# A gated DeltaNet layer on eight cores: inverses by diagonal halves, whole tiles as chunks, a three-step state chain

## The chip, the cores and the metric

The kernel runs on the eight cores of one Trainium2 chip (trn2). There is no exchange between cores: each one computes its own share from its own inputs. The metric is the time of one execution on the slowest core, in microseconds (us). Before the change the median of three runs is 591.03 us (590.16 to 592.26). The profile shown here is of one more execution: 595.19 us, 593.4 us of it between the first and the last instruction on core 1, the slowest.

Engines by their short names: PE is TensorE (matmuls; PEld its weight loads), DVE is VectorE, ACT is ScalarE, POOL is GpSimd, SP is SyncE, whose queue issues every DMA here. PSUM has eight banks of 512 fp32 values for each of 128 partitions; only PE writes matmul results there.

## The reference

One inference step of a two-layer network on 512 latent tokens and, apart from them, 128 context tokens. Width 1024, four heads of 128. Layer 0 holds the part that the change touches, a bidirectional gated DeltaNet in chunks:

```python
gc = jnp.cumsum(_to_chunks(g), axis=-1)
decay = jnp.exp(jnp.where(tri, gc[..., :, None] - gc[..., None, :], -jnp.inf))
m = jnp.where(strict, jnp.einsum("bhncd,bhnsd->bhncs", kb, k) * decay, 0.0)
a = m + jnp.eye(CHUNK)
u = triangular_solve(a, vb); w = triangular_solve(a, kb * jnp.exp(gc)[..., None])

def step(s, inp):                       # over the chunks, s is 128 x 128 for each head
    v_new = u_i - w_i @ s
    o_i = qg_i @ s + attn_i @ v_new
    s = s * gl_i + kg_i.T @ v_new
```

The result does not depend on how long a chunk is. Beside it stand a short gated convolution, an output projection, a pooling mixer (layer 1), two gated feed-forward parts (width 2816) and, for each layer, six modulation vectors `silu(c) @ w_ada + b_ada`.

## The kernel before, in words

Seven cores take 128 tokens of the latent sequence each (neighbouring windows overlap by 64), the eighth the context. A core's own tile of 128 tokens needs the DeltaNet state that the other 384 tokens leave at its edges, forward from the left and backward from the right; so every core also computes keys, values and gates of three neighbour tiles (`OTHERS = 3`), but no queries.

There are five batches (`NBATCH`) of systems to invert, each of four heads: the own tile forward and backward (b = 0, 1) as chunks of 128 tokens, and three neighbour tiles (b = 2 to 4), each of which holds two chunks of 64. An inverse is built by levels: level l joins triangular blocks of 2^l tokens to blocks of twice the size. In one level, for each batch, POOL masks the system (`gsys = msys * lmask`, L1195), PE forms z = gsys·xsys (L689), ACT copies it to SBUF (L1012), PE forms dx = tsys·z (L689), DVE subtracts it from the inverse so far (`xsys`, L1478), PE transposes that (L555) and ACT copies the transpose (`tsys`, L1025). Own batches take seven levels (0 to 6), neighbours six (`batch_levels`).

Between levels the queues hold other work in a fixed order (`AFTER`): after level 0 the value products V1 and V2, after 1 V3, after 2 the value transposes vt and q, after 3 kq, qss and cg, after 4 hx and bg, after 5 gate. Their weights come through a ring of four slots (`mix_ring`, 1 MB a unit); a unit is loaded when its slot's last user is done. DVE also does the modulation: 96 row blocks (`ada`, L1279, 512 KB each) through a ring of four slots (`ada_ring`), and tables of counts (`ADA_LEVEL` and the others) say how many blocks DVE takes at which point of its queue. A block whose load has not landed stops DVE, with all that is queued behind it. SP issues ada blocks and mix units in one order (L464, L472); a load that must wait for its slot holds up all later ones.

After the levels: uw = inverse times right sides (L729, copied by ACT, L1036), the transition A (L738) and the offset B (L689) for each chunk of the neighbours, which DVE brings from PSUM into `amat` (L1503) and `bmat` (L1514, with POOL having put scaled start states there, L1177). Then the chain: `NPOS = 6` steps, in each of which both directions multiply their state by their A (PE, L689) and DVE adds `bmat` under a mask (`cur`, L1522). Steps in which a direction has no chunk are masked to the identity. Then the own tile: kS, qS, vn, o, Sn, the projection wo (its half of the short convolution, L757, fills waits on PE; the other, L805, follows), and the feed-forward parts (L822 to L848), whose weights (`ring`, L477) overlie the DeltaNet buffers, so that their first load waits for Sn.

## Time and profile before

| | before |
|---|---|
| median of three runs | 591.03 us |
| profiled execution (its span) | 595.19 us (593.4) |
| PE busy in the span | 499.1 us (84%) |
| DVE busy | 395.0 us (67%) |
| ACT, POOL busy | 231.6 us, 91.6 us |
| DMA | 146.14 MB, mean 246 GB/s |
| from 104 to 263 us | the levels |
| from 274 to 307 us | uw, A, B and the chain |
| from 344 us | the two feed-forward parts |

A busy share over the whole span mixes stages with different limits; the stages are told apart by the windows below. "Busy" on PE is the modelled end of pipelined matmuls. An fp32 matmul leaves two PEld and two PE records, a transpose one of each. Clock means TensorE's granted clock, as a share of 2.4 GHz.

### The profile page before, as it was taken

The numbers are of one execution on the slowest core, as the hardware profiler recorded it, in microseconds if no ns is written. First come the engines' busy times: TensorE is split into PE (matmuls) and PEld (weight loads), VectorE is DVE, ScalarE is ACT, GpSimd is POOL, SyncE is SP. The second block draws the span as 40 slices with busy tenths as digits, with TensorE's granted clock in tenths as the row PEclk, the third lists the DMA queues.
The fourth block names the chain that finished last, engine by engine and source line by source line (L and its number), as shares of the span: only waits on it lengthen the run. The fifth ranks groups of instructions, "written<-read, shape, count | busy, mean of one in ns | idle before, by whom it ended". The sixth has DMA issues, their size and how long they took to land.

```text
span 593.4 us, 6634 instructions; the slowest of 8 cores (584.4 to 593.4 us)
## 1 busy us (share of the span) xinstructions
PE 499.1 (84%) x2334; PEld 357.8 (60%) x2334; DVE 395.0 (67%) x662; ACT 231.6 (39%) x378; POOL 91.6 (15%) x73
## 2 busy tenths in 40 slices
PE   7267987693979969995989289999997689999995
PEld 2233347543779869954785177666663567666662
DVE  3554678987776868857997665766625755756533
ACT  4422156201234421231012666555617266564622
POOL 0000000430340729428100100101110000000000
PEclk9998997797989979997999679999999779999999
DMA  8999993438399988997077999999979319999900
GB/s 199 329 287 306 305 312 118 141 93 261 100 299 315 310 257 257 290 327 224 1 199 215 308 309 318 340 331 326 320 287 290 139 40 319 328 335 325 337 17 35
DMA packets 28118, 146.14 MB, mean 246 GB/s; under 512 B 3123, under 2 KB 3123, under 8 KB 17076
## 3 DMA queue, kind: packets, MB, share of 16 engines
q1 hardware_dynamic: 28086, 145.72, 77.3%
q8 instruction: 19, 0.31, 0.2%
q14 instruction: 13, 0.11, 0.1%
HBM read 144.66 MB, written 1.05 MB: 246 GB/s over the span
## 4 chain that ended last, share of the span: by engine, by line
PE 52%; DMA 22%; DVE 16%; issue 4%; ACT 4%; SPq 1%; DVEq 0%; ACTq 0%
DMA ada_ring<-in_w_rows 20%; PE ps L848 13%; PE ps L822 7%; PE ps L824 7%; PE ps L823 7%; DVE junk L1279 6%; PE ps L689 3%; PE ps L555 3%; PE ps L587 3%; PE ps L613 2%; DMA ring<-in_w_ffn 2%; PE ps L749 2%; PE ps L603 1%; PE ps L595 1%; DVE amat L1503 1%
## 5 line engine op out<-in xcount | busy, mean ns | idle before, releaser
L1279 DVE SCALAR_TENSOR_TENSOR junk<-ada_ring,cond 128x1024 bf16<-128x1024 f32 x96 | 127.6, 1330 | 52.7 <-DMA ada_ring<-in_w_rows 47.4
L1584 DVE TENSOR_TENSOR w_lo<-ring,w_hi 128x2048 fp32r<-128x2048 f32 x44 | 98.9, 2287 | 24.8 <-ACT w_hi L1077 24.8
L1077 ACT ACTIVATE w_hi<-ring 128x2048 fp32r<-128x2048 f32 x44 | 81.5, 1900 | 8.6 <-DVE junk L1279 5.1
L822 PE MATMUL ps<-w_hi,h_hi 128*128 128x512 f32 x176 | 77.1, 438 | 6.0 <-DVE h_lo L1602 6.0
L848 PE MATMUL ps<-ring,hid 128*128 128x512 f32 x176 | 78.8, 592 | 0.0
L824 PE MATMUL ps<-w_hi,h_lo 128*128 128x512 f32 x176 | 70.5, 400 | 0.0
L823 PE MATMUL ps<-w_lo,h_hi 128*128 128x512 f32 x176 | 70.4, 400 | 0.0
L1195 POOL TENSOR_TENSOR gsys<-msys,lmask 128x512 f32<-128x512 f32 x32 | 39.2, 1247 | 185.1 <-DVE msys L1414 111.0
L848 PEld LDWEIGHTS ps<-ring,hid 128*128 128x128 f32 x176 | 32.3, 190 | 35.4 <-issue 35.3
L1613 DVE SCALAR_TENSOR_TENSOR convd<-ps,cols,convd 128x127 f32<-128x127 f32 x44 | 13.3, 344 | 53.2 <-ACT convd L1129 53.2
L822 PEld LDWEIGHTS ps<-w_hi,h_hi 128*128 128x128 f32 x176 | 34.3, 195 | 17.8 <-issue 10.3
L587 PE MATMUL ps<-hT,mix_ring 128*128 128x512 f32 x64 | 31.9, 660 | 10.7 <-DMA mix_ring<-in_w_mix 7.7
L823 PEld LDWEIGHTS ps<-w_lo,h_hi 128*128 128x128 f32 x176 | 34.4, 195 | 10.1 <-issue 3.3
L824 PEld LDWEIGHTS ps<-w_hi,h_lo 128*128 128x128 f32 x176 | 34.2, 194 | 7.7
L1121 ACT ACTIVATE gusb<-ps 128x512 f32<-128x512 f32 x22 | 13.1, 596 | 65.0 <-PE ps L824 65.0
L689 PE MATMUL ps<-gsys,tsys 128*128 128x128 f32 x216 | 28.3, 296 | 9.3 <-ACT gsys L1012 9.3
L689 PEld LDWEIGHTS ps<-gsys,tsys 128*128 128x128 f32 x216 | 27.8, 212 | 9.5 <-ACT gsys L1012 9.5
L689 PE MATMUL ps<-xsys,gsys 128*128 128x128 f32 x216 | 26.2, 281 | 5.3 <-DVEq L1451 5.3
L587 PEld LDWEIGHTS ps<-hT,mix_ring 128*128 128x128 f32 x64 | 13.3, 212 | 28.2 <-issue 28.2
L689 PEld LDWEIGHTS ps<-xsys,gsys 128*128 128x128 f32 x216 | 25.7, 197 | 6.9 <-issue 6.9
L613 PE MATMUL ps<-hT,mix_ring 128*128 128x128 f32 x256 | 29.2, 275 | 0.0
L603 PE MATMUL ps<-hT,mix_ring 128*128 128x512 f32 x64 | 29.1, 612 | 0.0
(232 smaller groups left out, 702.8 us busy)
## 6 DMA issues: line engine op xcount, KB each, us to landing
ring<-in_w_ffn SPq DMA_DIRECT2D x67, 1024.0 KB, 9.7
ada_ring<-in_w_rows SPq DMA_DIRECT2D x96, 512.0 KB, 6.5
mix_ring<-in_w_mix SPq DMA_DIRECT2D x18, 1024.0 KB, 11.6
x_in<-in_x SPq DMA_DIRECT2D x3, 512.0 KB, 9.8
lmask<-in_lmask SPq DMA_DIRECT2D x1, 1024.0 KB, 14.8
const<-in_const SPq DMA_DIRECT2D x1, 640.0 KB, 15.8
x<-in_x SPq DMA_DIRECT2D x1, 512.0 KB, 5.3
state<-in_state SPq DMA_DIRECT2D x1, 512.0 KB, 12.6
```

The costliest lines, as they stand in the source:

```text
L587: last = nc.tensor.matmul(outs[h], w[:, k % 4, P * h:P * (h + 1)], hT[:, k], start=k == 0, stop=k == KD - 1)
L603: last = nc.tensor.matmul(out, w[k // 4][:, k % 4, P * h:P * (h + 1)], hT[:, k], start=k == 0, stop=k == KD - 1)
L613: last = nc.tensor.matmul(out[:, P * h:P * (h + 1)], w[k // 4][:, k % 4, P * h:P * (h + 1)], hT[:, k, 0:P], start=k == 0, stop=k == KD - 1)
L689: last = nc.tensor.matmul(out[:, P * h:P * (h + 1)], lhs[:, h], rhs[:, h], start=True, stop=True)
L822: nc.tensor.matmul(out, hi, w_high, start=first, stop=False)
L823: nc.tensor.matmul(out, hi, w_low, start=False, stop=False)
L824: return nc.tensor.matmul(out, lo, w_high, start=False, stop=stop)
L848: last = nc.tensor.matmul(out, hid[:, j % 3, f], w[:, f, 512 * i:512 * (i + 1)], start=j == 0 and f == 0, stop=j == GROUPS - 1 and f == 1)
L1077: nc.scalar.activation(w_hi[:, HI_ORDER[v % HI_SLOTS]], ring[:, i % FFN_SLOTS], ACT.Copy).then_inc(s_whi, 1)
L1195: nc.gpsimd.tensor_tensor(gsys[:, b], msys[:, b], every(lmask[:, mask_at(l, b)]), ALU.mult).then_inc(s_g, 1)
L1279: V.scalar_tensor_tensor(out=junk[:], in0=ada_ring[:, ada_n % ROW_SLOTS], scalar=1.0, in1=cond[:], op0=ALU.mult, op1=ALU.mult, accum_out=m ...
L1584: V.tensor_tensor(w_lo[:, i % FFN_SLOTS], ring[:, i % FFN_SLOTS], w_hi[:, HI_ORDER[v % HI_SLOTS]].bitcast(F32), ALU.subtract).then_inc(s_w ...
```

## The change

Three things. (1) The inverse is kept as two 64x64 diagonal halves for every batch, the upper on partitions 0 to 63, the lower on 64 to 127; a level's products are 64x64 matmuls, each half in its own quarter of the array (`by_halves`): eight for each batch in place of four, on 64 columns in place of 128. Transposes become matmuls against a 64x64 identity. POOL, ACT and DVE work on 256 columns in place of 512. Level 6, now for all five batches, joins the halves with `mcross`. POOL multiplies the decays by beta ahead of the systems; ACT copies the finished halves into `xsys` after level 5. (2) A neighbour tile whose two halves run in one direction is one chunk of 128 tokens: constants, masks and sums follow, and there are three positions in place of six. (3) The chain has three steps. PE starts each with the offset product B into the chain's bank and adds A·s to it there; ACT brings A from PSUM with the sign changed; POOL multiplies the state by its decay; DVE adds the two.

Counts move as well: `ADA_LEVEL`, `ADA_LAST` (6 blocks ahead of the chain), and of the short convolution's products two stand after qS, one after vn and five after Sn (before: three in the chain, one after vn, four after Sn).

```diff
-OWN_LEVELS, OTHER_LEVELS = 7, 6
+LEVELS = 7
+IN_HALF = LEVELS - 1
+HALF = P // 2
-ADA_KEYS, ADA_CONV, ADA_GATES, ADA_DECAY, ADA_GRAM, ADA_LEVEL = 6, 1, 1, 1, 4, (10, 9, 9, 9, 9, 6)
-ADA_LATE, ADA_CHAIN, ADA_OWN = 12, (1, 1, 1, 1, 1, 1), 3
+ADA_KEYS, ADA_CONV, ADA_GATES, ADA_DECAY, ADA_GRAM, ADA_LEVEL = 6, 1, 1, 1, 4, (8, 7, 10, 9, 12, 8)
+ADA_LAST, ADA_OWN = 6, 3
...
+            def by_halves(name, lhs, rhs, crossed=False):
+                out = begin(name)
+                for h in range(NH):
+                    for s in range(2):
+                        to, by = sides[s], sides[s ^ crossed]
+                        last = nc.tensor.matmul(out[to, HALF * h:HALF * (h + 1)], lhs[by, h], rhs[by, h] if rhs is not half_ident
+                                                else half_ident[by], start=True, stop=True)
+                end(name, last)
...
-                        products(("z", l, b), gsys[:, b], xsys[:, b])
+                    by_halves(("z", l, b), (gsys if l < LEVELS - 1 else mcross)[:, b], ysys[:, b], l == LEVELS - 1)
...
-                        products(("dx", l, b), tsys[:, b], gsys[:, b])
+                    by_halves(("dx", l, b), tsys[:, b], zsys[:, b])
...
-                            transposed(("t", l, b), [xsys[:, b, h] for h in range(NH)])
+                    by_halves(("t", l, b), (ysys if l else gsys)[:, b], half_ident)
...
-                for a in range(2):
-                    products(("B", i, a), kgz[:, i, a], uw[:, i, :, 0])
...
-            for j in range(NPOS):
+            for j in range(OTHERS):
                 for c in range(2):
-                    pos = j if c == 0 else NPOS - 1 - j
-                    pe.wait_ge(*emptied(("A", pos // 2, 1)))
+                    i, out = at(c, j), begin(("chain", c, j))
+                    for h in range(NH):
+                        nc.tensor.matmul(out[:, P * h:P * (h + 1)], kgz[:, i, c, h], uw[:, i, h, 0],
+                                         start=h == 0, stop=False, skip_group_check=True)
+                for c in range(2):
+                    i, out = at(c, j), bank_of(("chain", c, j))
+                    pe.wait_ge(*emptied(("A", i, 1)))
                     if j:
                         pe.wait_ge(*emptied(("chain", c, j - 1)))
                     s_in = state[:, c] if j == 0 else cur[:, c, j % 2]
-                    products(("chain", c, j), amat[:, pos // 2, :, pos % 2], s_in)
-                for _ in range((2, 1)[j] if j < 2 else 0):
-                    short_conv_out(*fill.pop(0))
+                    for h in range(NH):
+                        last = nc.tensor.matmul(out[:, P * h:P * (h + 1)], amat[:, i, h, c], s_in[:, h],
+                                                start=False, stop=h == NH - 1, skip_group_check=True)
+                    end(("chain", c, j), last)
...
+                    nc.scalar.activation(amat[:, i, 2 * j:2 * j + 2].rearrange("p h a e -> p (h a e)"), bank_of(("A", i, j)),
+                                         ACT.Copy, scale=-1.0).then_inc(read_sem(("A", i, j)), 1)
...
+                nc.gpsimd.tensor_tensor(xsys[:, b], xsys[:, b], along(beta5[:, b]), ALU.mult).then_inc(s_w, 1)
...
+                    nc.gpsimd.tensor_tensor(decayed[:, c], s_in, along(egl[:, i, c]), ALU.mult).then_inc(s_s0, 1)
...
-                    V.scalar_tensor_tensor(out=cur[:, c, (j + 1) % 2], in0=heads(ready(n)), scalar=chain_mask[:, 0, c, pos:pos + 1],
-                                           in1=bmat[c][:, pos], op0=ALU.mult, op1=ALU.add).then_inc(read_sem(n), 1)
-                ada(ADA_CHAIN[j])
+                    dve.wait_ge(s_s0, 2 * j + c + 1)
+                    V.tensor_tensor(cur[:, c, (j + 1) % 2], heads(ready(n)), decayed[:, c], ALU.add).then_inc(read_sem(n), 1)
```

PE's queue from the value products after level 0 to level 2, before (L603 are V1 and V2, then V3; z, dx and t follow in turn):

```order
L603 MATMUL ps<-hT,mix_ring 128x512 x16
L689 MATMUL ps<-xsys,gsys 128x128 x20
L689 MATMUL ps<-gsys,tsys 128x128 x20
L555 MATMUL ps<-const,xsys 128x128 x20
L603 MATMUL ps<-hT,mix_ring 128x512 x8
```

The same place now (`ysys` is the inverse by halves, `zsys` the copy of z):

```order
L606 MATMUL ps<-hT,mix_ring 128x512 x16
L703 MATMUL ps<-ysys,gsys 64x64 x40
L703 MATMUL ps<-zsys,tsys 64x64 x40
L703 MATMUL ps<-const,ysys 64x64 x40
L606 MATMUL ps<-hT,mix_ring 128x512 x8
```

Each step of a level has 40 small matmuls in place of 20; what stands between the levels is unmoved.

PE's queue from gate to the first steps of the chain, before:

```order
L622 MATMUL ps<-mix_ring,hT 128x512 x8
L689 MATMUL ps<-xsys,gsys 128x128 x8
L689 MATMUL ps<-gsys,tsys 128x128 x8
L729 MATMUL ps<-vbk,xsys 128x256 x12
L738 MATMUL ps<-kgz,uw 128x256 x4
L689 MATMUL ps<-uw,kgz 128x128 x8
...
L749 MATMUL ps<-diag,const 128x512 x2
L689 MATMUL ps<-state,amat 128x128 x8
L757 MATMUL ps<-mix_ring,yT 128x512 x2
L689 MATMUL ps<-cur,amat 128x128 x8
```

The same place now:

```order
L625 MATMUL ps<-mix_ring,hT 128x512 x8
L703 MATMUL ps<-ysys,mcross 64x64 x40
L703 MATMUL ps<-zsys,tsys 64x64 x40
L739 MATMUL ps<-vbk,xsys 128x256 x12
L748 MATMUL ps<-kgz,uw 128x256 x12
L757 MATMUL ps<-diag,const 128x512 x2
L778 MATMUL ps<-uw,kgz 128x128 x8
L787 MATMUL ps<-state,amat 128x128 x8
L778 MATMUL ps<-uw,kgz 128x128 x8
L787 MATMUL ps<-cur,amat 128x128 x8
```

The last level has five batches in place of two; the products B moved from behind each A into the chain, 8 ahead of each step's 8.

DVE's queue from level 5 to the chain now (L1521 the subtraction of level 5, L1309 ada blocks, L1495 to L1501 the gate, L1514 level 6, L1543 the chain); before, 6 blocks stood ahead of the gate, two subtractions behind it, and one block between any two of the six chain steps:

```order
L1521 TENSOR_TENSOR ysys<-ysys,ps 128x256 x5
L1309 SCALAR_TENSOR_TENSOR junk,mod<-ada_ring,cond 128x1024 x8
L1495 TENSOR_SCALAR xn<-xn 128x512
L1497 RECIPROCAL xn<-xn 128x512
L1499 TENSOR_TENSOR xn<-ps,xn 128x512
L1501 TENSOR_TENSOR xn<-xn,cols 128x512
L1514 TENSOR_SCALAR xsys<-ps 64x4x64 x10
L1531 TENSOR_TENSOR mod<-mod,cols 128x32
L1534 SCALAR_TENSOR_TENSOR fold<-mod,cols 128x8
L1309 SCALAR_TENSOR_TENSOR junk,mod<-ada_ring,cond 128x1024 x6
L1543 TENSOR_TENSOR cur<-ps,decayed 128x512 x6
```

The blocks that stood in the chain now stand ahead of it.

## Rows read from the trace of the kernel before

**Rows 1.** The page: share of the span by engine in the chain that ended last.
```profile
PE 52%; DMA 22%; DVE 16%; issue 4%; ACT 4%; SPq 1%; DVEq 0%; ACTq 0%
```

**Rows 2.** Windows: us, engines' busy us (x instructions), PEclk, DMA share, GB/s.
```profile
118.00:163.00 45.00, 35.68 (x155) 23.37 (x154) 35.34 (x60) 7.24 (x14) 12.25 (x10) 0.86 0.52 149
163.00:263.00 100.00, 90.25 (x723) 85.16 (x722) 74.10 (x125) 30.45 (x54) 43.35 (x31) 0.95 0.93 294
263.00:274.00 11.00, 2.67 (x13) 2.01 (x12) 10.69 (x12) 1.79 (x3) 10.86 (x10) 0.84 0.98 268
274.00:307.00 33.00, 31.25 (x192) 26.46 (x193) 28.67 (x61) 2.99 (x5) 7.71 (x8) 0.95 0.35 106
```

**Rows 3.** DVE's timeline: start us, us, the instruction; level 0's blocks, the gate.
```profile
124.86 1.21 DVE L1279 SCALAR_TENSOR_TENSOR junk<-ada_ring,cond 128x1024 bf16<-128x1024 f32 x1
...
142.31 1.22 DVE L1279 SCALAR_TENSOR_TENSOR junk<-ada_ring,cond 128x1024 bf16<-128x1024 f32 x1 [0.86 <-DMA ada_ring<-in_w_rows]
...
267.17 1.25 DVE L1458 TENSOR_SCALAR xn<-xn 128x512 f32<-128x512 f32 x1
...
273.18 1.28 DVE L1478 TENSOR_TENSOR xsys<-xsys,ps 128x512 f32<-128x512 f32 x2
```

**Rows 4.** PE's timeline: V1 and V2, a t, a z, both parts of uw.
```profile
118.23 14.98 PE L603 MATMUL ps<-hT,mix_ring 128*128 128x512 f32 x32
...
153.51 2.35 PE L555 MATMUL ps<-const,xsys 128*128 128x128 f32 x20
...
162.56 4.63 PE L689 MATMUL ps<-xsys,gsys 128*128 128x128 f32 x40
...
262.83 2.76 PE L729 MATMUL ps<-vbk,xsys 128*128 128x256 f32 x12
...
273.91 4.57 PE L729 MATMUL ps<-vbk,xsys 128*128 128x256 f32 x12 [8.33 <-DVE xsys L1478]
```

**Rows 5.** PEld by line: loads of 16 columns; of 16 rows; ns min/median/max.
```profile
L595 PEld LDWEIGHTS ps<-hT,cols x16: 92/97/97, 70.7 to 76.7; 128*16 128x16 f32 x16
...
L629 PEld LDWEIGHTS ps<-const,extra x4: 133/136/138, 84.7 to 84.9; 16*128 16x128 f32 x4
```

**Rows 6.** PEld's timeline: loads of 16-row transposes, and of matmuls of one column.
```profile
84.73 0.32 PEld L629 LDWEIGHTS ps<-const,extra 16*128 16x128 f32 x4 [0.76 <-issue]
...
201.45 0.97 PEld L678 LDWEIGHTS ps<-const,extra 128*128 128x128 f32 x8
```

**Rows 7.** Groups by form, 104 to 328 us: busy us, mean ns | idle before.
```profile
L1195 POOL TENSOR_TENSOR gsys<-msys,lmask 128x512 f32<-128x512 f32 x32 | 39.2, 1247 | 185.1 <-DVE msys L1414 111.0 <-PE ps L689 70.9 <-DVE tsys L1480 3.1
L613 PE MATMUL ps<-hT,mix_ring 128*128 128x128 f32 x256 | 29.2, 275 | 0.0
L613 PEld LDWEIGHTS ps<-hT,mix_ring 128*128 128x128 f32 x256 | 28.8, 192 | 0.0
...
L603 PE MATMUL ps<-hT,mix_ring 128*128 128x512 f32 x48 | 22.0, 617 | 0.0
L1478 DVE TENSOR_TENSOR xsys<-xsys,ps 128x512 f32<-128x512 f32 x27 | 17.7, 683 | 9.0 <-PE ps L689 8.8 <-DVE qf L1340 0.2
...
L1480 DVE TENSOR_TENSOR tsys<-const,gsys 128x512 f32<-128x512 f32 x5 | 6.1, 1214 | 0.0
...
L738 PE MATMUL ps<-kgz,uw 128*128 128x256 f32 x24 | 5.7, 379 | 0.0
...
L1414 DVE SCALAR_TENSOR_TENSOR msys<-ps,gates,xsys 128x128 f32<-128x128 f32 x20 | 5.5, 343 | 0.7 <-DVE msys L1414 0.7
```

**Rows 8.** PE's timeline: the chain's first step, kS behind its last, four fills.
```profile
290.57 1.95 PE L689 MATMUL ps<-state,amat 128*128 128x128 f32 x16
...
306.72 2.05 PE L689 MATMUL ps<-cur,kT 128*128 128x128 f32 x16 [0.39 <-DVE cur L1522]
...
316.88 3.60 PE L757 MATMUL ps<-mix_ring,yT 128*128 128x512 f32 x8
```

**Rows 9.** The chain of waits behind Sn: start us, us, what.
```profile
322.82 11.05 DMA ring<-in_w_ffn
```

More of the change, by code:

```diff
@@ L36 @@
 EPS = 1e-6
[L37 to L38 removed]
+LEVELS = 7
+IN_HALF = LEVELS - 1
+HALF = P // 2
+LMASKS = NBATCH * IN_HALF
 UNIT = 4 * 512
@@ L639, in _ @@
                 nc.tensor.matmul(out[:, 4 * b:4 * b + 4], cum[b], g5[:, b], start=True, stop=True)
-            for a, b, what in ((0, 2, "ones"), (2, NBATCH, "chunk_ones")):
-                nc.tensor.matmul(out[:, 20 + 4 * a:20 + 4 * b], C[what], g5[:, a:b], start=True, stop=True)
-            for a in range(2):
-                last = nc.tensor.matmul(out[:, 40 + 12 * a:52 + 12 * a], C[f"half_{a}"], g5[:, 2:], start=True, stop=True)
-            end("sums", last)
+            nc.tensor.matmul(out[:, 20:28], C["ones"], g5[:, 0:2], start=True, stop=True)
+            for i in range(OTHERS):
+                nc.tensor.matmul(out[:, 28 + 4 * i:32 + 4 * i], C[f"tot_{i + 1}"], g5[:, 2 + i], start=True, stop=True)
+            end("sums", nc.tensor.matmul(out[:, 40:64], C["ones"], gdir, start=True, stop=True))
             for b in range(NBATCH):
@@ L740, in _ @@
                     end(("A", i, j), last)
-                for a in range(2):
-                    products(("B", i, a), kgz[:, i, a], uw[:, i, :, 0])
             def row(r):
@@ L1372, in _ @@
             own.sync()
-            V.tensor_tensor(g5[:, 2:], g5[:, 2:], soft[:, 1:, 4:8], ALU.add).then_inc(s_gd, 1)
+            own.tick(V.tensor_tensor(g5[:, 2:], g5[:, 2:], soft[:, 1:, 4:8], ALU.add))
+            own.sync()
+            for a in range(2):
+                last = V.tensor_tensor(gdir[:, :, a], g5[:, 2:], in_dir[:, :, a:a + 1].to_broadcast([P, OTHERS, NH]), ALU.mult)
+            last.then_inc(s_gd, 1)
             ada(ADA_GATES)
@@ L1406, in _ @@
             ada(ADA_GRAM)
+            sides = (slice(0, HALF), slice(HALF, P))
             def system(b):
@@ L1410, in system @@
                 p = heads(ready(n))
-                dve.wait_ge(s_dec, 2 * b + 1 if b < 2 else b + 3)
-                dve.wait_ge(*filled(("R", b)))
-                for h in range(NH):
-                    last = V.scalar_tensor_tensor(out=msys[:, b, h], in0=p[:, h], scalar=beta5[:, b, h:h + 1],
-                                                  in1=xsys[:, b, h], op0=ALU.mult, op1=ALU.mult)
+                dve.wait_ge(s_w, b + 1)
+                for s in range(2):
+                    r, q = sides[s], sides[1 - s]
+                    V.tensor_tensor(mdiag[r, b], p[r, :, r], xsys[r, b, :, r], ALU.mult)
+                    last = V.scalar_tensor_tensor(out=mcross[r, b], in0=p[r, :, q], scalar=cross[r, b:b + 1],
+                                                  in1=xsys[r, b, :, q], op0=ALU.mult, op1=ALU.mult)
                 last.then_inc(s_m, 1)
@@ L1747 @@
             edge_r[j] = o < length // CHUNK - 1
-        chain = np.zeros((2, 2, NPOS), np.float32)
-        chain[0, 0], chain[0, 1] = forward, backward
-        chain[1] = 1 - chain[0]
-        fwd_tok = np.repeat(np.array(forward), CHUNK).reshape(OTHERS, P).T
+        fwd_tok, bwd_tok = (np.repeat(np.array(v), CHUNK).reshape(OTHERS, P).T for v in (forward, backward))
+        cross = np.zeros((P, NBATCH), np.float32)
+        cross[HALF:, 0], cross[:HALF, 1] = 1, 1
+        for i in range(OTHERS):
+            cross[HALF:, 2 + i] = fwd_tok[:, i].all()
+            cross[:HALF, 2 + i] = bwd_tok[:, i].all()
         packed = {
@@ L1771 @@
         by_tile = [np.repeat(np.array(forward[2 * i:2 * i + 2]), CHUNK)[None, :] for i in range(OTHERS)]
-        cums = [same & np.where(f, r <= c, r >= c) for f in by_tile]
-        m["const"] = np.stack([r == c, r <= c, r >= c, r >= 0 * c, *cums, same, (r < CHUNK) & (c >= 0), (r >= CHUNK) & (c >= 0)],
-                              axis=1).astype(np.float32)
-        masks = [level(l, True) for l in range(OWN_LEVELS)] + [level(l, False) for l in range(OWN_LEVELS)]
+        tots = [(same | cross[:, 2 + i].any()) for i in range(OTHERS)]
+        cums = [tot & np.where(f, r <= c, r >= c) for f, tot in zip(by_tile, tots)]
+        m["const"] = np.stack([r == c, r <= c, r >= c, r >= 0 * c, *cums, *tots, (r % HALF == c)], axis=1).astype(np.float32)
+        masks = [level(l, True) for l in range(IN_HALF)] + [level(l, False) for l in range(IN_HALF)]
         for f in by_tile:
-            masks += [np.where(f, level(l, True), level(l, False)) for l in range(OTHER_LEVELS)]
+            masks += [np.where(f.T, level(l, True), level(l, False)) for l in range(IN_HALF)]
         m["lmask"] = np.stack(masks, axis=1).astype(mybir.dt.np(BF16))
```

266 lines of the change are left out of this document (131 added, 135 removed).

## The prediction

> **What bounds the kernel now.** I read the page's chain of waits first: PE holds 52% of it, DMA 22%, DVE 16% [rows 1], so the span is not one engine's. The windows then tell the stages apart [rows 2]. From 163 to 263 us PE is busy 90 of 100 us and the DMA engines 93% at 294 GB/s: here two resources are full together. From 118 to 163 PE is busy 36 of 45 us, and the DMA moves only 149 GB/s, since the ada ring waits for DVE. From 263 to 274 PE works 2.7 of 11 us. From 274 to 307 it works 31 of 33, with the DMA at 35%. The feed-forward parts behind that are not touched: their first weights wait for Sn, and the chain of waits there runs over a weight load of 11.05 us [rows 9]. Whatever the change wins or loses ahead of Sn moves the end by as much, so I follow the time at which kS starts, 306.72 us [rows 8].
>
> Two places explain the empty stretches. Level 0 hands DVE ten ada blocks from 124.86 on; the tenth starts at 142.31, 1.94 us apart [rows 3], and the V convolutions queue behind it, with the ACT copies of level 1 behind those. At the end DVE does the gate from 267.17 to 273.18 and subtracts level 6 only then [rows 3]; half of uw waits 8.33 us for it [rows 4].
>
> **The small products, the cost that decides.** One step of a level for five batches takes 4.63 us as z or dx and 2.35 us as t [rows 4]: 0.93 and 0.47 us a batch. Now a batch has eight matmuls, or 16 pairs of a weight load and a matmul record. No row of before shows a 64x64 matmul, so I bound it. A weight load of 16 columns shows 97 ns [rows 5], one of 128 columns 192 ns [rows 7]: 0.85 ns a column. Matmuls of one streamed column still take a pair every 0.111 us ((0.97 - 0.192) / 7) [rows 6], hardly less than the 0.116 (4.63 / 40) of 128 streamed columns: the load sets the pace, and it halves with its columns. So:
> - both lengths halved, the two halves of the array taking turns: 0.058 us a pair, 0.93 us a batch;
> - the two quarters overlapping fully: 0.46 us;
> - the pair's pace not falling at all: 1.85 us.
>
> I take 0.93. The nearest row is the transposes of 16 rows, whose pairs follow each other by 0.061 us ((0.32 - 0.136) / 3, with 0.136 us as one load's own time) [rows 5, 6]; that would be 0.98. So z and dx cost what they did, and t twice as much: the quarters save PE nothing, and the level stage gains only where PE waited for others.
>
> The Trainium skill, TensorEngine Tiling (Array Packing), section Key Properties, has different tiles load and multiply in parallel, which would give the 0.46; its section Gotcha 1: PSUM Pressure says that different row tiles cannot use one PSUM bank at the same time, and here both halves of a batch write one bank, which would give the 0.93. No row of before decides between them; by the first the total is the 567 of the overlap rival, by the second the forecast.
>
> **The levels, step by step.** Ahead of them the gates gain two small DVE steps and a sum, which I put at 0.5 us. POOL's five multiplications by beta (1.25 us each as the masks [rows 7], 6 us) lie beside DVE's convolution and four ada blocks; without that cover they would cost those 6 us. The systems are 20 DVE instructions of 256 columns in place of 20 of 128: between 0.343 (128 columns) and 0.683 us (512) [rows 7], so 0.4 us, 8.0 against 5.5. Level 0's DVE work halves: five times 0.68 + 1.21 [rows 7] becomes five times 0.95, 4.7 us less. The blocks of level 0 then start at 124.9 + 0.5 + 2.5 - 4.7 = 123.2, and eight of them, 1.94 apart, end at 138. PE's five first transposes take twice as long, 2.35 us more, 2.8 at the clock of 0.86 [rows 2], so V1 starts at 121 in place of 118.2 [rows 4] and V2 ends at 136. DVE has then done the eight blocks and goes on with the convolutions, while PE's first dx of level 1 is due at 141.6.
>
> From 121 PE has, in its order: the work between levels at its old price, L603 22.0, L613 29.2 [rows 7], gate 7.3 (16 records at the rate of L603's 48), vt 1.9 (16 at 0.117), kq and qss 1.8, together 62.2 us; five levels of 15 batch steps and a sixth of 10, 85 times 0.93 = 79.1 us; and six handovers, where the last dx goes through DVE (0.35 us on 256 columns) before its t, 0.5 us each, 3 us. That ends at 265.3. DVE can keep up with it: by then it needs 50 more blocks (26.2 MB), ten mix units and the state, 37.2 MB from 123.2 on, which at the 294 GB/s of the full stretch [rows 2] takes 126.5 us, to 249.7; the gate's 6.0 us and three batches of level 6 (six subtractions of 0.37) end at 258. So both limits lie 7 us apart, PE's is the later, and POOL's masks and ACT's copies, halved, lie beside PE.
>
> **uw to kS.** Then all of uw runs behind level 6 (before, three of six banks were done early): twice 2.76 [rows 4], 5.5 us. A is 5.7 [rows 7], and DVE's work of bringing out A and B beside it is gone: ACT takes A out beside PE. The row products take 1.8 (four records at L603's rate). A chain step is 16 matmuls, 8 of B and 8 of A, twice 1.84 us; DVE's addition and POOL's two multiplications (2.5 us) fit beside the next step's B, so PE's 3 x 3.68 = 11.0 count, against 16.15 for six steps now (306.72 - 290.57 [rows 8]). With 0.4 us for the last addition kS starts at 265.3 + 5.5 + 5.7 + 1.8 + 11.0 + 0.4 = 289.7, that is 17.0 us earlier. The six ada blocks ahead of the chain (1.3 us each, 8 us from 267 on) are done by the first addition at about 282; should they wait for weights, that addition is what waits.
>
> **Behind kS.** Two fills of 0.9 us (3.60 / 4 [rows 8]) now stand ahead of vn: 1.8 us later. A fifth fill behind Sn delays oT by about 1 us, which the weight load of [rows 9] hides. Sum: -17.0 + 1.8 = -15.2 us. The profiled execution took 595.19 us, so 580.0 for one like it; it lies 4.16 us above the median of 591.03, and the median becomes 575.8, say 576.
>
> **The rivals.**
> *The quarters overlap.* At 0.46 us PE needs 62 + 39 us and waits; the ada stream binds, ending at 249.7, uw starts at 258, with 2.7 us more for a colder clock (the 4.57 against 2.76 of [rows 4]). kS at 285, gain 21.7 - 1.8 = 19.9: 571; with the DMA at its full rate (294 / 0.93 = 316 GB/s) uw starts at 249.5, and it is 563. Middle 567. For it: nothing in rows forbids it. Against it: pairs at 0.061 us are the closest that any row shows.
>
> *The stream keeps its pace.* If the blocks come as in before's levels on average (52 blocks, ten units and the state, 38.3 MB, from 124.9 to 267.2 [rows 3], 269 GB/s), level 5's blocks end at 261 and uw starts at 269.5: kS at 294, gain 12.6 - 1.8 = 10.8: 580. Six mix units are asked for by SP only when PE has finished an earlier one, and hold up the blocks behind them; that speaks for it.
>
> *Slower: the pace of a pair does not fall.* One mechanism: each of the small matmuls costs what a large one does. About 90 batch steps (the 85 and five first transposes) lie on PE's path, which is full. Each 0.1 us above 0.93 costs 9 us; the gain of 15.2 is gone at 0.93 + 0.17 = 1.10 us a batch, 0.069 us a pair, and at 1.85 the time is 576 + 83 = 659. For it: the pair of one column is no faster than that of 128 [rows 6]. Against it: loads of fewer columns are shorter [rows 5], and pairs at 0.061 do occur.
>
> The Trainium skill, TensorE: Matmul & The Clock Gate, section Wait — 56ns, not 53.3ns?, names about 62 ns of sequencer time for each matmul where hardware decode is off. By that alone a batch would be 0.99 us and the total about 581.
>
> *Nothing to be seen.* Near 1.10 us a batch the two sides cancel.
>
> **How the numbers follow.** Forecast (0.93, PE paces the levels) 0.46, 568 to 584. Overlap 0.23, 561 to 571. The stream's old pace 0.12, about 580. Slower 0.13, from 593 up to 659. Cancelling 0.06, 589 to 593. A difference under 0.3% (1.8 us) can't be told from none here. Faster: 0.46 + 0.23 + 0.12 = 0.81; the same 0.06; slower 0.13. The range that leaves out most of the slower case and the lowest part of the overlap is 560 to 594.
>
> **What would show it.** Right: t takes about 4.6 us for five batches, z and dx as well; V1 starts near 121 and uw near 265; PE shows no wait over 2 us between 145 and 260; chain steps are 3.7 us apart; kS at about 290. If steps take 2.3 us and PE waits for DVE behind ada blocks, it was the overlap. If steps take over 5.5 us, the slower case. If DVE idles on ada loads in level 5 and uw starts only near 270, the stream. The forecast is wrong as a whole if kS comes earlier without the end following it.

## The result, and the profile after

The changed kernel takes 586.94 us (median of 11 executions) where the kernel before took 592.31 beside it; the ratio is 0.9919, with a 95% interval of 0.9889 to 0.9948. That is some 4.8 us less. The forecast was 15 us less: 576, with a range of 560 to 594. The sign was right, the size was three times too large. (In some executions the cores of a die get a lower clock for most of the span and the time rises by some per cent; the comparisons leave these out, and a ratio is given where enough others remain.)

The profiled execution took 590.1 us, its slowest core (7) 588.2. The page of that core, the chain that ended last, by engine and by line; it answers to [rows 1]:

```profile
PE 47%; DMA 27%; DVE 17%; ACT 4%; issue 4%; SPq 1%; DVEq 0%; ACTq 0%
DMA ada_ring<-in_w_rows 25%; PE ps L867 13%; PE ps L841 7%; DVE junk L1309 7%; PE ps L843 7%; PE ps L842 7%; PE ps L558 2%; PE ps L757 2%; DMA ring<-in_w_ffn 2%; PE ps L739 2%; PE ps L691 1%; PE ps L778 1%; PE ps L787 1%; PE ps L748 1%; PE ps L900 1%
```

PE's share fell from 52 to 47%, that of DMA rose from 22 to 27%, and nearly all of it is one line, the loads of the ada rows. What PE gave up, the stream took. The windows of core 1, the core of [rows 2], in the same stretches (us, busy us of PE, PEld, DVE, ACT and POOL with instructions, granted clock, DMA share, GB/s):

```profile
118.00:163.00 45.00, 41.01 (x552) 27.25 (x553) 36.14 (x77) 11.89 (x27) 11.42 (x15) 0.90 0.71 222
163.00:263.00 100.00, 81.21 (x1178) 74.74 (x1176) 73.95 (x121) 23.92 (x57) 34.74 (x28) 0.77 0.93 299
263.00:274.00 11.00, 6.92 (x20) 5.70 (x21) 10.03 (x22) 2.39 (x4) 0.00 (x0) 0.56 0.71 228
274.00:307.00 33.00, 33.00 (x191) 28.61 (x190) 13.79 (x26) 9.38 (x20) 9.03 (x7) 0.81 0.25 75
```

From 163 to 263 PE now idles 19 us in place of 10, while the DMA is as full as it was. The clock column is new: 0.95 before in the second and fourth stretch, 0.77 and 0.81 now. In the last stretch DVE works 14 of 33 us and the DMA moves 75 GB/s: room that nothing uses.

PE's timeline on core 1 (start us, us, instruction, in brackets the wait ahead of it), against [rows 4, 8]: V1 and V2, a z, a t late in the levels, uw, A, the first chain step (B, then A·s) and kS.

```profile
119.03 15.23 PE L606 MATMUL ps<-hT,mix_ring 128*128 128x512 f32 x32
134.19 2.55 PE L703 MATMUL ps<-ysys,gsys 64*64 64x64 f32 x80
...
239.50 4.53 PE L703 MATMUL ps<-const,ysys 64*64 64x64 f32 x80 [5.70 <-DVE ysys L1521]
...
267.08 8.35 PE L739 MATMUL ps<-vbk,xsys 128*128 128x256 f32 x24 [8.97 <-DVE xsys L1514]
275.25 6.47 PE L748 MATMUL ps<-kgz,uw 128*128 128x256 f32 x24
...
283.65 2.31 PE L778 MATMUL ps<-uw,kgz 128*128 128x128 f32 x16
285.79 2.31 PE L787 MATMUL ps<-state,amat 128*128 128x128 f32 x16
...
296.46 2.39 PE L691 MATMUL ps<-cur,kT 128*128 128x128 f32 x16
```

z for five batches takes 2.55 us, not the 4.6 of the forecast. The t of level 5 takes 4.53 us at a lower clock: from 235 to 245 us, with PE's wait in it, the granted clock is 0.60 in the mean. PE waits for DVE ahead of the t of level 5 and ahead of uw. DVE's timeline on core 1 says why; it answers to [rows 3]: the last ada block of level 5, the gate, the ten evictions of level 6, and the first addition of the chain.

```profile
257.09 1.23 DVE L1309 SCALAR_TENSOR_TENSOR junk<-ada_ring,cond 128x1024 bf16<-128x1024 f32 x1 [1.36 <-DMA ada_ring<-in_w_rows]
...
258.24 0.42 DVE L1495 TENSOR_SCALAR xn<-xn 128x512 f32<-128x512 f32 x1
258.70 3.35 DVE L1497 RECIPROCAL xn<-xn 128x512 f32<-128x512 f32 x1
...
263.42 4.41 DVE L1514 TENSOR_SCALAR xsys<-ps 64x256 f32<-64x256 f32 x10
...
287.14 0.69 DVE L1543 TENSOR_TENSOR cur<-ps,decayed 128x512 f32<-128x512 f32 x1 [9.41 <-PE ps L787]
```

PE's last dx ends at about 258, as DVE's last block does. Then 5.2 us of gate and 4.4 us of evictions stand between it and uw. Later DVE has nothing to do for 9.4 us.

### The profile page after: what moved, and what is told of

Same layout as the page of the kernel before. It is cut to its first block, busy times and chain, and to the rows that moved or that the text cites. A ratio compares the mean times of both kernels' runs of the same rounds, so it can differ in the third digit from the quotient of the medians.

```text
span 588.2 us, 8323 instructions; the slowest of 8 cores (577.2 to 588.2 us)
## 1 busy us (share of the span) xinstructions
PE 499.8 (85%) x3188; PEld 356.4 (61%) x3188; DVE 372.6 (63%) x630; ACT 233.6 (40%) x400; POOL 76.3 (13%) x70
## 4 chain that ended last, share of the span: by engine, by line
PE 47%; DMA 27%; DVE 17%; ACT 4%; issue 4%; SPq 1%; DVEq 0%; ACTq 0%
DMA ada_ring<-in_w_rows 25%; PE ps L867 13%; PE ps L841 7%; DVE junk L1309 7%; PE ps L843 7%; PE ps L842 7%; PE ps L558 2%; PE ps L757 2%; DMA ring<-in_w_ffn 2%; PE ps L739 2%; PE ps L691 1%; PE ps L778 1%; PE ps L787 1%; PE ps L748 1%; PE ps L900 1%
## 5 line engine op out<-in xcount | busy, mean ns | idle before, releaser
L1309 DVE SCALAR_TENSOR_TENSOR junk<-ada_ring,cond 128x1024 bf16<-128x1024 f32 x96 | 122.6, 1277 | 57.4 <-DMA ada_ring<-in_w_rows 51.9
L867 PEld LDWEIGHTS ps<-ring,hid 128*128 128x128 f32 x176 | 32.3, 190 | 35.4 <-issue 35.3
L841 PEld LDWEIGHTS ps<-w_hi,h_hi 128*128 128x128 f32 x176 | 34.3, 195 | 17.8 <-issue 10.2
L616 PE MATMUL ps<-hT,mix_ring 128*128 128x128 f32 x256 | 34.9, 308 | 0.0
L616 PEld LDWEIGHTS ps<-hT,mix_ring 128*128 128x128 f32 x256 | 34.4, 223 | 0.1
L1219 POOL TENSOR_TENSOR gsys<-mdiag,lmask 128x256 f32<-128x256 f32 x30 | 25.2, 862 | 56.6 <-PE ps L703 43.0
L703 PE MATMUL ps<-const,ysys 64*64 64x64 f32 x400 | 17.7, 264 | 14.6 <-DVE ysys L1521 12.2
L590 PEld LDWEIGHTS ps<-hT,mix_ring 128*128 128x128 f32 x64 | 12.9, 205 | 25.5 <-issue 25.5
L703 PEld LDWEIGHTS ps<-const,ysys 64*64 64x64 f32 x400 | 16.8, 176 | 15.3 <-DVE ysys L1521 12.9
L558 PE MATMUL ps<-const,xn 128*128 128x128 f32 x28 | 7.1, 368 | 21.5 <-ACT xn L1122 12.8
```

The costliest lines, as they stand in the source:

```text
L590: last = nc.tensor.matmul(outs[h], w[:, k % 4, P * h:P * (h + 1)], hT[:, k], start=k == 0, stop=k == KD - 1)
L616: last = nc.tensor.matmul(out[:, P * h:P * (h + 1)], w[k // 4][:, k % 4, P * h:P * (h + 1)], hT[:, k, 0:P], start=k == 0, stop=k == KD - 1)
L703: last = nc.tensor.matmul(out[to, HALF * h:HALF * (h + 1)], lhs[by, h], rhs[by, h] if rhs is not half_ident else half_ident[by], start=Tru ...
L841: nc.tensor.matmul(out, hi, w_high, start=first, stop=False)
L867: last = nc.tensor.matmul(out, hid[:, j % 3, f], w[:, f, 512 * i:512 * (i + 1)], start=j == 0 and f == 0, stop=j == GROUPS - 1 and f == 1)
L1219: nc.gpsimd.tensor_tensor(gsys[:, b], mdiag[:, b], every(lmask[:, IN_HALF * b + l], n=NH, m=HALF), ALU.mult)\
```

## The experiments

The table has the profiled executions: the first record of uw and of kS in PE's timeline and the spans, as the mean over eight cores (each read from its own timeline), and the slowest span. The kernel before had done half of uw earlier, so its uw stands apart.

| kernel | uw | kS | uw to kS | kS to feed-forward | span, mean | span, slowest |
|---|---|---|---|---|---|---|
| before | (260.2) | 303.8 | (43.6) | 34.6 | 588.6 | 593.4 |
| changed, first chip | 265.6 | 294.5 | 28.9 | 37.6 | 582.1 | 588.2 |
| changed, a3 | 268.1 | 293.5 | 25.3 | 35.6 | 579.2 | 588.8 |
| e8, products twice | 290.6 | 317.1 | 26.5 | 35.4 | 602.4 | 608.7 |
| e9, gate late | 262.7 | 289.5 | 26.9 | 35.5 | 575.5 | 578.9 |
| e10, blocks moved | 255.6 | 283.1 | 27.5 | 35.7 | 569.0 | 574.2 |
| v3, both | 252.1 | 278.9 | 26.8 | 38.1 | 567.0 | 575.6 |
| e4, no stream | 233.5 | 258.9 | 25.4 | 35.7 | 544.9 | 550.5 |

From the first feed-forward product to the end it is 249 to 251 us on every core. The first two rows are of the first chip, a3 is of a second, e8, e9, e10, v3 and e4 are of a third; differences of a few us between them can be the chip's.

**Are the quarters cheap because they take turns?** e1 does all heads of one half, then those of the other:

```
-  for h in range(NH):
-      for s in range(2):
+  for s in range(2):
+      for h in range(NH):
```

> Each batch step does its four heads in the first half of the array, then the four in the second, instead of one head in both halves in turn; nothing else changes. Theory Q (two quarters working at once bring the granted clock to 0.81): steps no longer overlap, z of five batches goes from 2.55 to about 4.6 us, the clock of the level stage stays at 0.95 to 1.0 and the core means at 0.92; the levels are then paced by PE and the median is about 583 (580 to 588). Theory D (it is the work without pauses): steps go to 4.6 us as well, the clock still falls to 0.81, and the median is about 600. If z stays at 2.55 us, the overlap does not need the alternation, and time and clock stay at those of the changed kernel (587, 0.88).

PE's timeline of e1, core 1, a z of five batches (three of its 80 records stand in the lines behind it):

```profile
138.09 3.09 PE L703 MATMUL ps<-ysys,gsys 64*64 64x64 f32 x77
```

3.09 us, or 0.039 us a pair, within one half; 2.55, or 0.032, in turn. So taking turns is worth 17% of a step; most of the difference to 0.93 is that a 64x64 pair is short in itself. The clock fell on cores 2, 3, 6 and 7 all the same (means of 0.878 to 0.891 there, 0.913 to 0.926 on the others). Theory Q had predicted neither, and both theories had put the step at 4.6 us. The median is 591.91 us.

**Does the clock cost the gain?** Several runs bear on it. First the changed kernel unaltered on two other chips:

> The changed kernel unaltered, beside the others of this group on one chip. If the fall of the granted clock to 0.81 belongs to the kernel (theories Q and D), at least half of the core pairs show a mean of 0.875 to 0.895 again and the median is 585 to 589. If it hangs on the chip and its moment, few pairs fall (the variant with the late gate, the same program up to 257 us, showed 3 of 16), cores lie at 0.91 to 0.925, and the median is nearer 583.

> The changed kernel once more, as the comparison for the three others on this chip: how many of its core pairs fall to 0.81 here, and what cores cost that do. On the first two chips 33 of 44 and 18 of 20 pairs had means below 0.90; a core that keeps its clock takes about 574 us, one that falls about 581.

In a2 the clock fell on nearly every core (19 of 20 pairs of cores lay below a mean of 0.90), and earlier on some than on the first chip; but there the kernel before fell too, in 26 of 52 pairs; the median is 595.25 us beside 596.81, and there is no ratio. In a3 none of the profiled cores fell to 0.81. Windows and PE's timeline of core 4:

```profile
274.00:307.00 33.00, 32.94 (x220) 27.62 (x219) 15.85 (x30) 10.86 (x30) 9.07 (x7) 1.00 0.26 81
```

```profile
267.35 7.22 PE L739 MATMUL ps<-vbk,xsys 128*128 128x256 f32 x24 [11.99 <-DVE xsys L1514]
...
281.61 1.95 PE L778 MATMUL ps<-uw,kgz 128*128 128x128 f32 x16
...
292.45 2.05 PE L691 MATMUL ps<-cur,kT 128*128 128x128 f32 x16
```

At full clock the three chain steps take 10.84 us (281.61 to 292.45; 12.81 on core 1 of the first chip), and the wait ahead of uw is longer, not shorter. The ratio in a3 is 0.9915 (0.9879 to 0.9952), that of the first chip 0.9919. So the fallen clock does not explain the missing gain: where PE is faster, it waits longer for DVE. It costs a single core some 6 us (574.2 against 581.0 on the first chip, 22 core spans with a mean clock above 0.90 and 66 below; 579.2 against 585.3 in a3), yet the slowest of eight gains little when all keep it.

What brings the fall on was the question of e6 and of the move of V2. e6 replaces the eight small products by two of the whole array, with `kT` in the place of the level's own operand, so that its output is not the reference's:

```
-  for h in range(NH):
-      for s in range(2): ... 64x64 products, 64 columns
+  for j in range(2):
+      last = nc.tensor.matmul(out[:, P * j:P * (j + 1)], kT[:, 0, 2 * j], ..., start=True, stop=True)
```

> Every batch step is two 128x128 products of 128 columns instead of eight 64x64 ones of 64: the whole array, no quarters, and about the same time on PE (0.46 us a batch against 0.51). The level's products are with a matrix that is not theirs, so the output is not the reference's. Theory Q (the quarter products bring the fall of the clock): pairs fall no oftener than in the kernel before. Theory D (PE's work without the old pause behind V2 brings it): pairs fall as often as in the changed kernel of this group. Time: 580 with few falls, 587 with many; the levels stay paced by the stream in both.

> The values of the third head block (V2) move from behind level 0 to behind level 1, so that V1 is followed by level 1 with its waits, and 512-column products are no longer done for 15 us on end before it. Theory D: the clock does not fall to 0.81 or falls on fewer cores; core means 0.91 to 0.93, core spans about 574 where it does not, median about 580. Theory Q: the clock falls as before, means 0.88, median 587 within 3 us.

> V2 behind level 1 once more, beside the changed kernel on one chip: level 1 now begins 7 us after V1 and PE pauses about 6 us from 136 on, as it did in the kernel before. Theory D: pairs fall clearly less often than in the changed kernel of this group, under half as often. Theory Q: as often. Time by either: the pause costs a core some 6 us, so 586 to 592.

e6: 587.74 us, ratio 0.9891 (0.9829 to 0.9954), one pair of 16 below 0.90. e2: 592.05, ratio 0.9959 (0.9924 to 0.9994), 6 pairs of 40. e7: 597.41 over four executions, 5 of 16; the changed kernel beside it, 8 of 36. The pause returns in e2, and with it the time of before, where the two theories had 580 and 587 us; but on none of these chips did the pairs fall often enough to tell the theories apart: what brings the fall on stays open. e6 shows something else. PE's timeline, core 4:

```profile
136.03 2.39 PE L701 MATMUL ps<-ysys,kT 128*128 128x128 f32 x20
...
241.80 4.63 PE L701 MATMUL ps<-const,kT 128*128 128x128 f32 x20 [9.53 <-DVE ysys L1520]
```

A batch step of two whole products takes 0.48 us (the second line, behind a wait and at a granted clock of 0.50, 0.93), a little less than the eight quarters' 0.51, and the time is the same. Two products can't do a batch's work, though: each of the four heads has weights of its own.

**What paces the levels?** e4 and e5 leave out the loads of all ada rows but four, in the changed kernel and in the one before:

```
+  if row_n < ROW_SLOTS:
       sp.dma_start(ada_ring[:, row_n % ROW_SLOTS], ...)
-  dve.wait_ge(s_rowl[ada_n % ROW_SLOTS], 16 * (ada_n // ROW_SLOTS + 1))
+  dve.wait_ge(s_rowl[ada_n % ROW_SLOTS], 16)
```

> Of the 96 ada rows only the first four are loaded; DVE does all 96 multiplications on those four rows, at the same places, and no longer waits for loads (the modulation is therefore not the reference's). Theory S (ada stream paces the levels): DVE's level-5 blocks end about 15 us or more before 257, uw starts before 252, the median is about 570. Rival (PE at the clock of 0.81 paces the levels): uw starts within 4 us of 267, median 583 to 588.

> The kernel before with only the first four ada rows loaded and all 96 multiplications done on them (the modulation is not the reference's), the counterpart of the changed kernel at 552.6 us without the stream. Theory S (the change does save PE time, and the stream hides it): about 575 to 580, that is 22 to 27 us above 552.6, so the change is worth four to five times its 5 us where the stream does not bind. Rival (the change saves little on PE itself): 555 to 565.

e4: 552.64 us, ratio 0.9286 (0.9250 to 0.9322). e5: 595.30 us, ratio 0.9858 (0.9684 to 1.0032), on a chip where most of its cores fell to a lower clock, so that it is read from the cores that did not. The page's chain by engine in e4, and uw on core 1:

```profile
PE 72%; DVE 12%; issue 5%; ACT 4%; DMA 4%; POOL 1%; SPq 1%; DVEq 0%; POOLq 0%; ACTq 0%
```

```profile
236.51 8.36 PE L740 MATMUL ps<-vbk,xsys 128*128 128x256 f32 x24 [7.44 <-DVE xsys L1515]
```

So the stream costs the changed kernel 34 us (579.2 to 544.9 in the means); even without it uw waits 7.4 us for DVE's gate and evictions. In e5 four cores kept their clock (2 to 5, 555.1 to 559.6 us, mean 557.6): the stream costs the kernel before 31 us. My expectation of e5, that the change is worth 22 to 27 us without the stream, failed: it is worth 12.7 (557.6 to 544.9), against 9.4 with it (588.6 to 579.2). The stream is the largest cost in both, but it hides only a few us of this change: 3 by these means, 8 if each run is taken against the kernel before on its own chip. For cores that kept their clock that kernel took 584.0 us on e5's chip and 588.0 on e4's, so without the stream the change is worth 16.5 us ((588.0 - 545.0) - (584.0 - 557.5)), and with it 8.2 on a3's chip (587.4 - 579.2).

e8 asks the other way: what if the small step had cost what I forecast? Each product is issued twice.

> Every 64x64 product of the levels is issued twice, to the same place, so a batch step costs PE 1.02 us in place of 0.51, a little over the 0.93 of the forecast; the 85 steps on PE's path add 43 us of its time. Theory S (the stream and DVE pace the levels, and PE waits): part of it falls into PE's waits, which a core without the stream shows to be some 20 us (level 6 at 222 in place of 252, level 1 at 127 in place of 135): uw comes 20 to 25 us later, median 606 to 612. If PE paced the levels already, all 43 us show: 630. If the stream had room for all of it, nothing shows: 588.

PE's timeline, core 4: z and the start of dx in level 1, the rest of dx behind a wait, the rest of level 6's dx, uw:

```profile
131.91 4.88 PE L703 MATMUL ps<-ysys,gsys 64*64 64x64 f32 x160
136.63 2.97 PE L703 MATMUL ps<-zsys,tsys 64*64 64x64 f32 x96
142.21 3.42 PE L703 MATMUL ps<-zsys,tsys 64*64 64x64 f32 x64 [2.61 <-issue]
...
286.18 0.74 PE L703 MATMUL ps<-zsys,tsys 64*64 64x64 f32 x18
289.62 5.63 PE L703 MATMUL ps<-zsys,tsys 64*64 64x64 f32 x137 [2.71 <-issue]
295.37 5.43 PE L739 MATMUL ps<-vbk,xsys 128*128 128x256 f32 x24
```

At 0.98 us a batch uw comes 22.5 us later than in a3 and the ratio is 1.0292 (1.0225 to 1.0358): slower than the kernel before. Theory S had said 20 to 25 us and 606 to 612; the median is 613.93. That looks like a blow to my sum, which had put uw at 265 with a step of 0.93. But on this core PE stands still for another 22.8 us inside the levels, in 12 pieces of 0.7 to 3.0 us like those shown, and the profile names no releaser for them ("issue").

These pieces are not the handovers between steps, for which I had allowed 3 us. Ahead of the one that ends at 142.21, ACT's last copy of z was done at 137.2, before PE stopped (ACT's timeline, core 4):

```profile
136.84 0.38 ACT L1028 ACTIVATE zsys<-ps 128x256 f32<-128x256 f32 x1 [0.55 <-PE ps L703]
```

The piece that ends at 289.62 falls inside a batch: 23 of the 160 records of this dx are done, a batch has 32, and within a batch the kernel waits for nothing. On all eight cores the pieces (9 to 12 of them, 18.9 to 22.8 us, 20.8 in the mean) lie at the same few places of PE's queue, whole multiples of 126 matmul records apart, to within one record. The changed kernel has one to three such pieces on a core (1.6 to 4.7 us on the first chip and in a3), e6, which has the fewest records, none. The queue of instruction loads on the pages moves 0.61 MB in e8, 0.43 MB in the changed kernel and 0.28 MB in e6, so PE waiting for its own instructions would explain them; no run tested that.

So e8 prices a step of 0.98 us together with these standstills, and not alone. Without the 20.8 us uw would start near 270 (an estimate, if PE then waited for nothing else), 2 us behind a3; my sum with a step of 0.98 gives 265.3 + 85 x 0.05 = 269.6. Theory S named the 20 to 25 us, but not their cause.

**How much is the gate, how much the stream?** The gate alone, moved behind the six blocks, twice:

```
   for n in AFTER.get(l - 1, ()):
-      after_level(n)
+      if n != "gate":
+          after_level(n)
...
   ada(ADA_LAST)
+  after_level("gate")
```

> DVE's four gate instructions (6 us) move from ahead of the level-6 evictions to behind the six ada blocks that follow them, where DVE was idle for 10 us before the first chain addition. If the gate work is on the path: uw, A and kS start about 6 us earlier, median about 581 (579 to 584). Rival (the stream or PE's dx of level 6 ends that stretch): under 2 us, median 585 to 588. The clock is expected as in the changed kernel, 0.88.

> The late gate once more, beside its companions on one chip. On the path as a whole: uw 5 to 6 us earlier than in the changed kernel (mean over cores 268 there without a fall of the clock), span 5 to 6 us shorter. Half on the path (level 5's last blocks then wait for loads instead): uw 2 to 3 us earlier. I expect 4: ratio to the kernel before 0.984.

e3: 585.99 us, ratio 0.9851 (0.9793 to 0.9910). e9: one undisturbed execution, 580.66. DVE's timeline of e9, core 1: the last block of level 5, the evictions directly behind it, and a block that then waits.

```profile
257.52 1.23 DVE L1309 SCALAR_TENSOR_TENSOR junk<-ada_ring,cond 128x1024 bf16<-128x1024 f32 x1 [0.79 <-DMA ada_ring<-in_w_rows]
...
258.67 4.41 DVE L1515 TENSOR_SCALAR xsys<-ps 64x256 f32<-64x256 f32 x10
...
268.66 1.23 DVE L1309 SCALAR_TENSOR_TENSOR junk<-ada_ring,cond 128x1024 bf16<-128x1024 f32 x1 [2.67 <-DMA ada_ring<-in_w_rows]
```

uw is 5.4 us earlier than in a3, kS 4.0, the mean span 3.7: the gate was on the path, and some of it comes back in uw to kS (e3's profiled execution, on the same chip as e9's, agrees: uw at 263.1, kS at 289.7 in the mean). The intervals of the ratios of e3 and a3 overlap, so that the gain of the whole kernel is likely, not certain. Then the blocks alone:

```
-ADA_LEVEL ... (8, 7, 10, 9, 12, 8)    ADA_LAST, ADA_OWN = 6, 3
+ADA_LEVEL ... (6, 6, 9, 8, 11, 6)     ADA_LAST, ADA_CHAIN, ADA_OWN = 8, 1, 4
   V.tensor_tensor(cur[:, c, (j + 1) % 2], ...)
+  if j < OTHERS - 1:
+      ada(ADA_CHAIN)
```

> Only the move of 8 ada blocks out of the levels, the gate left where it was. Theory S: 8 blocks are 4.2 MB, 14 us at 300 GB/s; what DVE then has to do behind the levels (eight blocks of 1.3 us ahead of the chain's first addition) gives some back: uw 8 to 12 us earlier, span 5 to 8 us shorter than the changed kernel, ratio to the kernel before 0.980. Rival (the gate is the wait and the blocks alone do nothing): ratio 0.990.

e10: 581.68 us, ratio 0.9725 (0.9651 to 0.9798). uw is 12.5 us earlier than in a3, the mean span 10.2 shorter, more than I expected (5 to 8). Eight blocks of 96 moved to where the DMA idled are worth more than the whole change.

**Both together.** The first version moved 14 blocks, seven of them to behind the new states:

> The changed kernel with the late gate, and 14 of the 54 ada blocks of the levels moved behind them: levels 6, 5, 7, 7, 9, 6; six blocks and the gate ahead of the chain; one block behind each of the six chain additions; five ahead of o; seven behind the new states. Theory S: each block fewer in the levels is worth up to 1.75 us (0.52 MB at 300 GB/s), 24 us in all; PE's own pace (level 6 at 228 without a stream) ends that earlier, so about 18 us less than with the late gate alone: 566 (562 to 572). Rival (the blocks only move the wait: chain additions and the first weights of the feed-forward come later by what the levels gain): 580 to 588.

590.49 us, ratio 0.9935 (0.9878 to 0.9992). The rival was right. DVE's timeline, core 6, the last block, then the first residual step queued behind it; and PE waiting for what follows:

```profile
303.97 1.23 DVE L1309 SCALAR_TENSOR_TENSOR junk<-ada_ring,cond 128x1024 bf16<-128x1024 f32 x1 [0.56 <-DMA ada_ring<-in_w_rows]
...
305.87 0.69 DVE L1595 TENSOR_TENSOR xn<-ps,row 128x512 f32<-128x512 f32 x1
```

```profile
319.63 1.97 PE L558 MATMUL ps<-const,xn 128*128 128x128 f32 x8 [17.90 <-ACT xn L1122]
```

That wait is 6.47 us on core 1 of the changed kernel. The second version moved eight and left two at the end, which is e10 with the late gate; the third took three more from ahead of the chain:

> The late gate, and 8 instead of 14 ada blocks moved out of the levels (6, 6, 9, 8, 11, 6): eight ahead of the gate and the chain, one behind each of the first four chain additions, four ahead of o, two behind the new states. The first version lost behind kS what it won ahead of it (kS to the first feed-forward product 50 us in place of 37), as seven blocks stood behind the new states, on the path. Theory S: kS comes 10 to 14 us earlier than in the changed kernel and the part behind it is at most 4 us longer: a core 7 to 10 us shorter, median 577 to 582. Rival (DMA and DVE are full from kS on, so any block moved there comes back): the median is within 3 us of the changed kernel.

> As the second rebalanced version, with five blocks ahead of the gate in place of eight, one behind each of all six chain additions and five ahead of o. In the second version the first addition came only behind eight blocks and the gate (272.9 on core 4, the row product at 265.9), and uw to kS took 31 us in place of 25. Expected: 3 to 4 us less there, ratio to the kernel before 0.970 (0.965 to 0.976). Rival: the blocks behind the additions cost the chain as much, ratio 0.976.

v2: 580.24 us, ratio 0.9763 (0.9712 to 0.9813), no better than e10 alone: eight blocks and the gate now stand ahead of the chain's first addition, and uw to kS takes 31.1 us in place of 27.5. v3: 574.14 us, ratio 0.9651 (0.9586 to 0.9715); it beats the kernel before by 3.5% and the changed one (0.9919) by about 2.7%. Its lead over e10 lies inside the two intervals. DVE's timeline of v3, core 1: the last block of the levels, the evictions, the gate and the first addition of the chain, with its block.

```profile
249.75 1.23 DVE L1309 SCALAR_TENSOR_TENSOR junk<-ada_ring,cond 128x1024 bf16<-128x1024 f32 x1
...
254.10 4.41 DVE L1515 TENSOR_SCALAR xsys<-ps 64x256 f32<-64x256 f32 x10 [3.11 <-PE ps L703]
...
270.42 0.41 DVE L1495 TENSOR_SCALAR xn<-xn 128x512 f32<-128x512 f32 x1
...
276.05 0.69 DVE L1545 TENSOR_TENSOR cur<-ps,decayed 128x512 f32<-128x512 f32 x1 [0.37 <-PE ps L787]
276.65 1.22 DVE L1309 SCALAR_TENSOR_TENSOR junk<-ada_ring,cond 128x1024 bf16<-128x1024 f32 x1
```

The evictions now wait for PE; PE still waits 1.6 us for the last of them.

## Why the prediction was wrong, step by step

**The step that failed first: the price of a small product, 0.93 us a batch.** It is 0.51 at full clock [rows 4 for before's]. I had both ends right (0.46 by full overlap) and chose the wrong one, since the transposes of 16 rows were the nearest row [rows 5, 6]. "The load sets the pace, and it halves with its columns" is what fell: a 64x64 pair takes 0.039 us even within one half (e1), against the 0.058 I worked out. The Trainium skill, TensorEngine Tiling (Array Packing), section Gotcha 1: PSUM Pressure, would have row tiles that share a PSUM bank exclude each other; here both halves of a batch write one bank and run faster in turn (2.55 us) than one after the other (3.09), which goes with the parallel work of its section Key Properties. Whether both write the bank in the same instant no run shows.

**The step that failed in the sum: "PE paces the levels, DVE and the stream keep up, to 258".** At 0.51 us a batch PE does not pace the levels: it idles 19 of the 100 us from 163 on, and without the stream uw starts at 233.5 (e4). The stream and what DVE has to do behind it set the end, and I had both too short. I took the 294 GB/s of the full stretch from level 0 on, and the windows show 222 in the first 45 us, where DVE has convolutions to do and the ring of four slots stands full; 72 GB/s less for 45 us are 3.2 MB, or 11 us at 294. The blocks of level 5 end at 258.2 in place of 249.7. Behind them come the gate and ten evictions, 4.41 us, of which I had counted six, 2.2 us. The errors nearly cancelled in one number: uw at 265.3 forecast, 267.1 measured on core 1. That agreement is luck; PE reached it waiting, not working. The 17.0 us by which kS was to come earlier became 10.3 on this core: 1.8 us are missing at uw and 5.0 between uw and kS. So the wrong price by itself took little from the gain; on this core the later stream and the clock did, and behind them (below) the spread of the cores.

**Up to level 0** the steps came out a little early: V1 at 119.0 on core 1 for 121 forecast, the first block of level 0 at 122.2 for 123.2.

**uw to kS.** 24.4 us forecast; 25.3 at full clock (a3), the chain 10.84 for 11.0. The step as a mechanism held. What I had not foreseen is the granted clock, which I took from the rows of before (0.95, [rows 2]) and which was 0.81 on every core of the profiled execution (on cores 2 and 3 until 287.5): 28.9 us, 4.5 more than forecast.

**Behind kS.** +1.8 us forecast; in the means +0.9 in a3 and +2.9 at the lower clock. From the first feed-forward product on nothing changed, as assumed.

**From one core to the slowest.** I followed one core. Its kS was to come 17.0 us earlier; the means fell by 9.3 and, in a3, 10.3 us. The mean span fell by 6.5 and 9.4 us, but the slowest of eight only by 5.2 and 4.6, since the cores now lie further apart, for a reason that stays open: the slowest is 9.6 us above the mean in a3, 4.8 before. Over the undisturbed executions on a3's chip it is 7.2 against 5.1.

**The rivals.** The overlap was true as a mechanism; its 567 was not, as the stream was given 294 to 316 GB/s. "The stream keeps its pace" came closest: 269 GB/s forecast; from level 0's first block at 122.2 to 258.2 the same 37.2 MB make 274. It put uw at 269.5 and kS at 294 (measured on core 1: 267.1 and 296.5), and its 580 misses the 587 by the lower clock and the spread. The slower rival, a pair whose pace does not fall, is refuted; its point of decision, 1.10 us a batch, stays untested, since e8 is slowed by its standstills. The 0.99 us a batch that the forecast gives behind it did not come either: 0.51. Of the signs that I named, two came, nearly as written, for the overlap and the stream: steps of 2.5 us with PE waiting for DVE, and DVE idle on ada loads in level 5.

## What to carry to other kernels

Before pricing an engine's work, ask at each handover what the next instruction's producer has queued in front of it: here 10 us of gate and evictions on DVE, late in the levels, stood ahead of uw, and the price of the matmuls no longer counted. A run that prices a step by issuing it twice also doubles its instructions: look at where its new waits stand before reading it (e8). Where a stream binds one stage and lies idle in the next, moving eight of its blocks is worth more than taking some 17 us of matmuls out of it (an estimate: 54 batch steps of 0.93 us and 27 of 0.47 before, 90 of 0.51 now); but each block lands on some queue, and behind the new states nearly all of it came back (v1). Follow all cores and not one, since the slowest is the time.

## What the hardware showed unexpectedly

- A 64x64 pair of weight load and matmul in fp32 follows the next by 0.032 us in alternating quarters, 0.039 in one. Four products of the whole array did a batch in 0.93 us before [rows 4], eight in quarters do it in 0.51.
- With twice the products PE stood still for 18.9 to 22.8 us a core at places that lie whole multiples of 126 matmul records apart (e8). What it waits for there no run shows.
- The granted clock has a third value between TensorE's two levels (1.2 and 2.4 GHz): 0.81. In the profiled execution of the changed kernel cores 2 and 3 fell to it during V1 and V2, near 128.5 us, and rose near 287.5; cores 0 and 1 fell near 147.5, cores 4 to 7 near 149, in V3, and rose near 310. PE had worked with hardly a pause from 119 on; but in a3 it did the same work at full clock. The Trainium skill, TensorE: Matmul & The Clock Gate, section Seeing it yourself, tells of a current limiter that takes a whole die to 13/16 (0.81) once three of its cores run dense matmuls. The value agrees; here pairs of cores fell, two of one die 19 us ahead of the other two, and eight dense cores also ran at 1.00. How often pairs fall differs by chip (37 of 48, 19 of 20 and 8 of 36 pairs with a mean below 0.90 for one and the same kernel, all executions), and what brings it on is not settled.
- On the first chip the cores that kept their clock took 574.2 us, in a3, where most kept it, 579.2. That cores share the stream's bandwidth, and gain when others slow down, would explain it, and the wider spread too; no run here tested it.
